# Gated DeltaNet: the head norm and the gated product merged into one stage, and the gates made inside the recurrence

## The edit

The norm and the gated product become one stage, `normed_down`. ScalarE squares in place of GpSimd, and TensorE's sums are issued three heads ahead of the products; the second weight unit's products trail the first's by three heads (`BEHIND`). The silu is replaced: in the slots from 8 on of the recurrence, a pair of gates is loaded, ScalarE takes tanh(z/2), VectorE makes z(1+tanh(z/2)), and the pair is stored back; the new stage multiplies by it and by 0.5. The table load for logarithm and exponential now stands at the end of the recurrence. `head_norm` and `gated_down` are gone.

```diff
+GATES = 3
+GATE0 = 8
...
+        gate, tanh = sb("gate", [P, 2 * GATES, T]), sb("tanh", [P, 2, T])
...
+            def gates(p):
+                if p >= GATES:
+                    sp.wait_ge(s.gate_stored, 32 * (p - GATES + 1))
+                for x in range(2):
+                    sp.dma_start(gate[:, 2 * (p % GATES) + x, :], k.z_d.ap()[2 * p + x]).then_inc(gate_in[p % GATES], 16)
+            def gated(p):
+                sp.wait_ge(s.gated, 2 * p + 2)
+                for x in range(2):
+                    sp.dma_start(k.z_d.ap()[2 * p + x], gate[:, 2 * (p % GATES) + x, :]).then_inc(s.gate_stored, 16)
...
             for u in range(NU):
+                if 0 <= u - 5 < GV // 2:
+                    gates(u - 5)
                 if u + VFS < NU:
                     values(u + VFS)
                 if NG <= u + 2 < NU:
                     rows(u + 2)
                 if u >= 6 and (u - 6) % 4 == 0:
                     ahead((u - 6) // 4)
-            sp.wait_ge(k.z_last, 32)
+                if 0 <= u - 7 < GV // 2:
+                    gated(u - 7)
+            sp.wait_ge(s.gate_stored, 16 * GV)
...
+            def tanhs(p):
+                act.wait_ge(gate_in[p % GATES], 32 * (p // GATES) + 32)
+                if p >= 1:
+                    act.wait_ge(s.gated, 2 * p)
+                for x in range(2):
+                    nc.scalar.activation(tanh[:, x, :], gate[:, 2 * (p % GATES) + x, :], ACT.Tanh, scale=0.5).then_inc(s.tanh_done, 1)
...
+                if 0 <= t - GATE0 < GV // 2:
+                    tanhs(t - GATE0)
             slots(step)
+            nc.scalar.preload_act_table_set("natural_log_exp_and_others")
...
+            def gates(p):
+                for x in range(2):
+                    dve.wait_ge(s.tanh_done, 2 * p + x + 1)
+                    g2 = gate[:, 2 * (p % GATES) + x, :]
+                    dve.scalar_tensor_tensor(out=g2, in0=tanh[:, x, :], scalar=1.0, in1=g2, op0=ALU.add, op1=ALU.mult)\
+                        .then_inc(s.gated, 1)
...
+                if 0 <= t - GATE0 < GV // 2:
+                    gates(t - GATE0)
...
-    head_norm(k, "gdn_on", GV, tile, k.ones[:, :], 1.0 / P, lambda g, j: g[:, 0:1],
-              ins["gdn_norm"].rearrange("o p -> p o"))
...
+BEHIND = 3
+ZS = 4
+
+
...
+        sq, rinv, z, a, gain = sb("sq", [P, 3, T]), sb("rinv", [P, 3, T]), sb("z", [P, ZS, T]), sb("a", [P, 2, T]), sb("gain", [P, 1])
...
-            for u in range(loaded, RAW_SLOTS):
-                load_unit(k, sp, u0 + u, cols(u), ring(u))
-            for kt in range(kts):
-                if kt >= 3:
-                    sp.wait_ge(scaled, kt - 2)
-                sp.dma_start(z[:, kt % 3, :], gate_d.ap()[kt]).then_inc(z_in[kt % 3], 16)
+            with nc.allow_non_contiguous_dma(reason="128 gains, feature on partitions"):
+                sp.dma_start(gain[:, :], gain_src).then_inc(gain_in, 16)
+            for i in range(kts):
+                if i == 3:
+                    for u in range(loaded, RAW_SLOTS):
+                        load_unit(k, sp, u0 + u, cols(u), ring(u))
+                if i >= ZS:
+                    sp.wait_ge(scaled, i - ZS + 1)
+                sp.dma_start(z[:, i % ZS, :], gate_d.ap()[i]).then_inc(z_in[i % ZS], 16)
...
+            def square(i):
+                if i >= 3:
+                    act.wait_ge(summed, i - 2)
+                nc.scalar.activation(sq[:, i % 3, :], value(i), ACT.Square).then_inc(squared, 1)
+            def logarithm(i):
+                act.wait_ge(summed, i + 1)
+                if i >= 3:
+                    act.wait_ge(scaled, i - 2)
+                nc.scalar.activation(two(rinv[:, i % 3, :]), halves(k.ps[2 + i % 2]), ACT.Ln, scale=1.0 / P, bias=k.eps[:, :])\
+                    .then_inc(log, 1)
+            def root(i):
+                act.wait_ge(log, i + 1)
+                nc.scalar.activation(rinv[:, i % 3, :], rinv[:, i % 3, :], ACT.Exp, scale=-0.5).then_inc(inv, 1)
+            square(0)
             split_hi(k, act, u0, ring(0), t0)
-            split_hi(k, act, u0 + 1, ring(1), t0)
-            for kt in range(kts + 1):
-                if kt < kts:
-                    act.wait_ge(z_in[kt % 3], 16 * (kt // 3) + 16)
-                    nc.scalar.activation(z[:, kt % 3, :], z[:, kt % 3, :], ACT.Silu).then_inc(gated, 1)
-                if kt > 0:
-                    act.wait_ge(scaled, kt)
-                    nc.scalar.copy(hi(kt - 1), a[:, (kt - 1) % 2, :]).then_inc(hi_ready, 1)
-            nc.scalar.preload_act_table_set("natural_log_exp_and_others")
+            square(1)
+            logarithm(0)
+            root(0)
+            square(2)
+            logarithm(1)
+            root(1)
+            for i in range(kts):
+                if i + 3 < kts:
+                    square(i + 3)
+                if i + 2 < kts:
+                    logarithm(i + 2)
+                act.wait_ge(scaled, i + 1)
+                nc.scalar.copy(hi(i), a[:, i % 2, :]).then_inc(hi_ready, 1)
+                if i + 2 < kts:
+                    root(i + 2)
+                if i == BEHIND - 1:
+                    split_hi(k, act, u0 + 1, ring(1), t0)
...
+            def norm(i):
+                dve.wait_ge(inv, i + 1)
+                dve.scalar_tensor_tensor(out=rinv[:, i % 3, :], in0=value(i), scalar=gain[:, 0:1], in1=rinv[:, i % 3, :],
+                                         op0=ALU.mult, op1=ALU.mult).then_inc(normed, 1)
+            def scale(i):
+                dve.wait_ge(normed, i + 1)
+                dve.wait_ge(z_in[i % ZS], 16 * (i // ZS) + 16)
+                if i >= 2:
+                    dve.wait_ge(lo_ready, i - 1)
+                dve.scalar_tensor_tensor(out=a[:, i % 2, :], in0=rinv[:, i % 3, :], scalar=0.5, in1=z[:, i % ZS, :],
+                                         op0=ALU.mult, op1=ALU.mult).then_inc(scaled, 1)
+            def low(i):
+                dve.wait_ge(hi_ready, i + 1)
+                dve.tensor_tensor(lo(i), a[:, i % 2, :], hi(i).bitcast(F32), ALU.subtract).then_inc(lo_ready, 1)
             split_lo(k, dve, u0, ring(0))
-            split_lo(k, dve, u0 + 1, ring(1))
-            def low(kt):
-                dve.wait_ge(hi_ready, kt + 1)
-                dve.tensor_tensor(lo(kt), a[:, kt % 2, :], hi(kt).bitcast(F32), ALU.subtract).then_inc(lo_ready, 1)
-            for kt in range(kts):
-                dve.wait_ge(gated, kt + 1)
-                if kt >= 2:
-                    dve.wait_ge(lo_ready, kt - 1)
-                dve.tensor_tensor(a[:, kt % 2, :], z[:, kt % 3, :], value(kt), ALU.mult).then_inc(scaled, 1)
-                if kt > 0:
-                    low(kt - 1)
+            dve.wait_ge(gain_in, 16)
+            norm(0)
+            for i in range(kts):
+                if i >= 1:
+                    low(i - 1)
+                if i == BEHIND + 1:
+                    split_lo(k, dve, u0 + 1, ring(1))
+                scale(i)
+                if i + 1 < kts:
+                    norm(i + 1)
             low(kts - 1)
...
+            def total(i):
+                pe.wait_ge(squared, i + 1)
+                if i >= 2:
+                    pe.wait_ge(log, i - 1)
+                for b, half in enumerate(HALVES):
+                    mm = pe.matmul(k.ps[2 + i % 2][:, b, 0:HT], k.ones[:, :], sq[:, i % 3, half], start=True, stop=True)
+                mm.then_inc(summed, 1)
             def one(u, kt):
                 s = ring(u) % SPLIT_SLOTS
                 whi = k.whi[:, s, :].rearrange("p (k n) -> p k n", k=kts)
@@ -2346,10 +2345,19 @@
                 mm = product(k, pe, k.ps[u % 4], whi[:, kt, :], wlo[:, kt, :], hi(kt), lo(kt), kt == 0, kt == kts - 1)
                 if kt == kts - 1:
                     mm.then_inc(k.tile_full, 1)
-            pe.wait_ge(k.lo_done, u0 + 2)
+            for i in range(3):
+                total(i)
+            pe.wait_ge(k.lo_done, u0 + 1)
             for kt in range(kts):
                 pe.wait_ge(lo_ready, kt + 1)
                 one(0, kt)
+                if kt + 3 < kts:
+                    total(kt + 3)
+                if kt == BEHIND:
+                    pe.wait_ge(k.lo_done, u0 + 2)
+                if kt >= BEHIND:
+                    one(1, kt - BEHIND)
+            for kt in range(kts - BEHIND, kts):
                 one(1, kt)
```

More of the change, by code:

```diff
@@ L1818, in gdn_back @@
         x5, z5, xz6 = sb("x5", [P, GRP, CH]), sb("z5", [P, GRP * 64]), sb("xz6", [P, 2, GRP * 64])
+        gate, tanh = sb("gate", [P, 2 * GATES, T]), sb("tanh", [P, 2, T])
         v_in = [k.sem(f"gdns_v{j}") for j in range(VFS)]
+        gate_in = [k.sem(f"gdns_gate{j}") for j in range(GATES)]
         names = ("masks", "diffed", "el_exp", "eq_exp", "dt_exp", "qd_done", "kd_done", "attn_done", "kq_ready",
@@ L1822, in gdn_back @@
                  "su_ready", "s_done", "o_ready", "o_done", "x5_ready", "x5_done", "z5_ready", "z5_done", "y5_ready",
```

(37 more changed lines are left out.)

## The computation

```python
def rms_norm(x, w):
    xf = x.astype(jnp.float32)
    y = xf * lax.rsqrt(jnp.mean(xf * xf, axis=-1, keepdims=True) + RMS_EPS)
    return (y * w.astype(jnp.float32)).astype(x.dtype)
...
def gated_deltanet(h, w_in, w_conv, a_log, dt_bias, w_norm, w_out):
...
    o = chunk_gated_delta_rule(q, k, v, g, beta)
    o = rms_norm(o, w_norm) * jax.nn.silu(z.reshape(b, t, GDN_V_HEADS, GDN_HEAD_DIM).astype(jnp.float32))
    return o.reshape(b, t, GDN_V_DIM).astype(h.dtype) @ w_out
```

## Baseline

| what | us |
|---|---|
| median of 3 runs (lowest to highest) | 1996.17 (1995.58 to 1998.62) |
| the profiled execution, its own time | 1995.92 |
| its span in the trace | 1994.1 |
| busy in the span: TensorE, VectorE, ScalarE, GpSimd | 1891.8, 1074.2, 865.8, 133.6 |
| the norm's first instruction starts | 505.40 |
| the gated stage's first instruction starts | 531.95 |
| first unit of the output projection added to h, start | 566.64 |
| first product of the third unit, start | 570.98 |

### One profiled run, no edit

How to read it: one execution, slowest core, us unless ns; L and a number is a source line. 1 busy time by engine, 2 the same in 40 slices (tenths; PEclk the granted TensorE clock), 3 DMA queues, 4 the chain that set the end, 5 groups by cost and what they waited for, 6 DMA issues and landing times. The chain is left out here.

```text
span 1994.1 us, 31494 instructions
## 1 busy us (share of the span) xinstructions
PE 1891.8 (95%) x12756; PEld 1698.7 (85%) x12756; DVE 1074.2 (54%) x1770; ACT 865.8 (43%) x1423; POOL 133.6 (7%) x156
## 2 busy tenths in 40 slices
PE   7999999999699999999989998999999998999987
PEld 6999999899499999999989976778888885787766
DVE  6656689975643444444453178534444347863343
ACT  5557763665642433333233256343323233424452
POOL 0001140000400000000000021000000002000101
PEclk8999999999799999999989998999999999999989
DMA  7223462232252222322222223123232322311101
GB/s 174 85 91 106 129 192 73 58 76 75 66 149 75 95 85 87 104 84 84 92 58 86 88 67 103 64 85 106 85 105 84 105 84 66 117 54 43 58 7 43
DMA packets 206174, 173.92 MB, mean 87 GB/s; under 512 B 42160, under 2 KB 181424, under 8 KB 206056
## 3 DMA queue, kind: packets, MB, share of 16 engines
q1 hardware_dynamic: 206056, 172.27, 29.1%
HBM read 161.40 MB, written 10.83 MB: 86 GB/s over the span
## 5 line engine op out<-in xcount | busy, mean ns | idle before, releaser
L163 DVE TENSOR_TENSOR main_wlo<-raw,main_whi 128x2048 fp32r<-128x2048 f32 x106 | 244.0, 2302 | 346.5 <-ACT main_whi L156 346.5
L156 ACT CAST main_whi<-raw 128x2048 fp32r<-128x2048 f32 x106 | 201.5, 1903 | 412.7 <-PE ps L178 411.4
L178 PE MATMUL ps<-ffn_xhi,main_whi 128*128 128x264 f32 (+1 forms) x768 | 207.1, 324 | 6.6 <-DVE ffn_xlo L648 6.6
L178 PE MATMUL ps<-ffn_xlo,main_whi 128*128 128x264 f32 (+1 forms) x768 | 207.1, 324 | 0.0
L178 PE MATMUL ps<-ffn_xhi,main_wlo 128*128 128x264 f32 (+1 forms) x768 | 207.1, 324 | 0.0
L178 PE MATMUL ps<-ffn_ahi,main_wlo 128*128 128x264 f32 (+1 forms) x768 | 205.2, 322 | 0.0
L178 PE MATMUL ps<-ffn_alo,main_whi 128*128 128x264 f32 (+1 forms) x768 | 205.0, 321 | 0.0
L178 PE MATMUL ps<-ffn_ahi,main_whi 128*128 128x264 f32 (+1 forms) x768 | 203.8, 320 | 0.0
L178 PE MATMUL ps<-gdn_xhi,gdnf_whi 128*128 128x264 f32 x768 | 161.4, 291 | 4.4 <-DVE gdn_xlo L519 4.4
L178 PE MATMUL ps<-gdn_xlo,gdnf_whi 128*128 128x264 f32 x768 | 156.9, 286 | 0.0
L178 PE MATMUL ps<-gdn_xhi,gdnf_wlo 128*128 128x264 f32 x768 | 156.8, 286 | 0.0
(11 more groups left out here) (499 smaller groups left out, 3731.5 us busy)
## 6 DMA issues: line engine op xcount, KB each, us to landing
raw<-in_ff_up_dram SPq DMA_DIRECT2D x32, 1024.0 KB, 5.3
raw<-in_ff_down_dram SPq DMA_DIRECT2D x32, 1024.0 KB, 5.0
raw<-in_gdn_in_dram SPq DMA_DIRECT2D x24, 1024.0 KB, 5.6
raw<-in_w_in_dram SPq DMA_DIRECT2D x14, 1024.0 KB, 5.3
raw<-in_mlstm_in_dram SPq DMA_DIRECT2D x12, 1024.0 KB, 5.3
raw<-in_gdn_out_dram SPq DMA_DIRECT2D x8, 1024.0 KB, 7.2
gdn_v_spilled<-gdn_o SPq DMA_DIRECT2D x16, 264.0 KB, 2.2
gdn_z_spilled<-gdn_o SPq DMA_DIRECT2D x16, 264.0 KB, 3.1
```

The source lines that it names most:

```text
L156: k.nc.scalar.copy(k.whi[:, slot % SPLIT_SLOTS, :], k.raw[:, slot, :]).then_inc(k.hi_done, 1)
L163: eng.tensor_tensor(k.wlo[:, s, :], k.raw[:, slot, :], k.whi[:, s, :].bitcast(F32), ALU.subtract).then_inc(k.lo_done, 1)
L178: mm = pe.matmul(ps[:, b, 0:k.width], w, x[:, half], start=first and n == 0, stop=last and n == 2)
```

## A guess before measuring

TensorE was taken to bound the recurrence's late slots and a three-engine ring the merged stage: 71.5 us, 6 more than before, plus 0.7 table load, less 1.7 clock dip, about +5. Predicted 2001 us, range 1992 to 2015.

## Measured

New time over old: 1.0041, so close to no change.

The changed kernel takes 2000.86 us (1997.13 to 2006.33, 13 runs) against 1993.35 us (1990.02 to 1998.62, 13 runs) of the kernel before, measured beside it: a ratio of 1.0041, 95% interval 1.0030 to 1.0052. It is slower, by about 8 us. Its profiled execution took 2002.86 us with a span of 2001.1.

The account below looks back on a forecast made before the run.

Parts of the forecast that it names:

- The ring: Merged stage: the order of sums, products, low parts, copies and logarithms closes a loop, 4.0 us a turn.
- the terms of the sum: One turn in the merged stage: copy 0.62, low part 0.70, logarithm 0.70, six products 0.7, sum 1.15, handovers about 0.15 us.
- The strongest way to a faster kernel: Merged stage: ring hides behind ScalarE's work, turn 2.6 us, ending at about 1983 us; faster was given 0.2.
- the thirteen turns: Merged stage, after the first copy: thirteen turns of the ring take 52 us.
- two weight splits: Inside the merged stage's thirteen turns: they add about 0.9 us.
- The low clock: Merged stage's ring: if TensorE's gaps bring the clock down, a turn costs up to 1.9 us more; only a risk.
- The start of the stage to the first copy's end: Merged stage, ahead of the thirteen turns: start to the first copy takes about 9.5 us.
- the end behind the last ring turn: Merged stage, after the thirteen turns: the last two heads and the next weight split take about 9 us.
- The gates in the recurrence: Recurrence's late slots: two tanh (about 1.3 us) and two products (about 1.5 us) fit in idle time, counted 0.
- The table load ahead of the stage's end: End of the recurrence: the table load now standing there costs 0.7 us.
- the clock dip behind the stage: Behind the merged stage, 570 to 580 us (clock 0.83): the dip should go, giving back about 1.7 us.

## Review

### Why the prediction was right in direction and short on the turns

The change made the kernel slower by 0.41% (0.30 to 0.52%), about 8 us; about 5 us slower was forecast, from 1996 to 2001 us. That the time itself, 2000.9 us, lies on the forecast 2001 is luck: the three runs from which the forecast started stood at 1996.2 us, 2.8 above the thirteen measured beside the changed kernel. The main cause is a ring of waits across three engines, made by the order of TensorE's instructions in the merged stage: the sum of squares of the head three ahead is issued behind the products of a head, those wait for its low part, that waits for ScalarE's copy, and ScalarE takes the logarithm of a later head, which needs that sum, before it copies the next head. One turn at full clock is 3.95 us where the work of a head needs 2.34. With the sums issued ahead of the wait for the low part, and nothing else changed, the stage fell from 75.3 to 53.4 us and the kernel took 1983.0 us, 0.57% less than the kernel before.

Point by point:

- The ring. It was forecast from the diff at 4.0 us a turn; at full clock it is 3.93 to 3.96. Its links, each from start to start, came within 0.15 us of the terms of the sum: copy to low part 0.66 us, low part to products 0.76, products 0.85, sum to logarithm 1.09, logarithm to the next copy 0.60.
- The strongest way to a faster kernel, that the ring hides behind ScalarE's four passes a head and a turn is 2.6 us, did not come: the turns were 3.95 us. Nor does ScalarE's load make them long: with the squares of thirteen heads left out the kernel took 2001.5 us, as with them, and ScalarE only waited longer for the sum (2.18 in place of 1.66 us).
- The step that was mis-sized is the thirteen turns. 52 us, and 0.9 more for two weight splits, were forecast, at full clock throughout; they took 56.84. The low clock had been seen only as a risk of up to 1.9 us a turn, on the ground that the last 5 us of the recurrence had held full clock at 2.92 us busy of 5. The next 5 us of the same trace, with TensorE idle for 2.66 us across their start, already showed a granted clock of 0.59 (length, busy time and instructions of TensorE, its weight loads, VectorE, ScalarE and GpSimd, clock, DMA share, GB/s):

```profile
505.00:510.00 5.00, 3.45 (x8) 2.73 (x9) 0.12 (x1) 1.98 (x2) 4.57 (x5) 0.59 0.01 0
```

  In the merged stage the clock stood at 0.50 before the first turn (510 to 515), and up to 540 us windows of 5 us show it between 0.53 and 0.81: the second weight unit's products were not there yet, and TensorE stood idle for 2.05 us between a sum and the next products. It was back at full only in the fifth turn, and the five took 25.28 us. With products added in these gaps, and before them, the five turns took 20.08 us and all thirteen 51.63; with products in the gaps alone the first turn stayed at 5.56 us, and the stage came down by 3.6 us in place of 5.2. So about 5 us of the stage's 75.3 are the clock's, 1.6 of them from the clock with which its first turn starts. These gains stand in the traces of the stage and not in the time: the two kernels took 2009.3 and 2002.2 us. The other 4.5 us of the 9.7 that the stage lost are the ring at full clock, less what the merge saves: with the ring broken the stage took 53.4 us, 12 less than the two stages before.
- The start of the stage to the first copy's end was 8.2 us (about 9.5 forecast) and the end behind the last ring turn 10.2 (about 9): that they cancel is luck.
- The gates in the recurrence were taken as free; it ran 0.60 us longer in the trace, most of it at one late transfer of decay rows. Made alone in the kernel before, they left its time as it was (a ratio of 1.0006, 0.9994 to 1.0017).
- The table load ahead of the stage's end was forecast at 0.7 us and cost 0.69; that the clock dip behind the stage would go was forecast at 1.7 us; it went (a clock of 1.00 in 580 to 600), and the stretch behind the stage is 1.39 us shorter.

### What to carry to other kernels

When two stages are merged, write down for each engine what stands between a wait and the instruction that frees it, and walk round until an instruction is met again: the sum of that loop is the least time of a turn (3.95 us here, against 2.34 of work), whatever the engines' busy shares say. An instruction that only looks ahead belongs in front of a wait, not behind it; here moving two lines was worth about 18 us. Where the ring leaves TensorE idle for microseconds in each turn, look up the granted clock window by window and price the links at both levels.

### What the runs showed of the hardware

- The clock can keep falling back inside a loop that does work in every turn: with gaps of 2.05 us in turns of 4.3 to 5.5 us, windows of 5 us show it between 0.53 and 0.81; with gaps of 1.32 us in turns of 3.95 us it stayed at 1.00.
- TensorE did not run the sum past the products that waited: in the ring the sum started at 547.57, right behind the last products, though its squares had been ready since 543.1 us and its result's place since 541.5. The Trainium skill, "PSUM — Partial Sum Buffer", section "Engine vs sequencer instructions", says that matrix products start and complete in program order; the trace agrees.
- Tanh among the exponentials of the recurrence brought no table load: the two passes took 1.16 us and the only load is the 1.28 us one ahead of the merged stage. The Trainium skill, "ScalarE activation tables: per-element evaluation and per-set limits", section "What a function is on this engine", says that two functions in one set need no switch and that two in different sets are one load of 1283 ns apart; the load in the trace, 1.28 us, agrees with the second; no load in the recurrence is what the first gives if tanh and the exponential lie in one set, and the trace does not name the set.
- A change in one stage came with a loss in another whose instructions are the same: 34 more matrix instructions in the merged stage came with three stops of 1.53 to 1.99 us in the first feed-forward stage, for which the profile shows no wait, and with 14.5 us there; with 18 more, without the products ahead of the first head, the stops were gone. That the place of the instructions in TensorE's stream sets them would fit and is not shown.
